# Gate and up of each expert as two runs of 256 columns, with the combine's fetch and the scaling of keys moved

## The edit

In the experts' stage, every expert but 16 now runs as expert 0 did (`one_of`): all eight chunks of the unit that lies first in the ring, 256 columns to a matmul, and its slot released; the transpose of the hidden rows before; then the other unit, and its slot released. TensorE waits for each unit by itself.

The reads of the experts' rows and of the gate row (`Combine.fetch`) are issued by ScalarE at the end of the experts' stage, into a room that outlives the stage (`handed`, with `mix`), and no longer at the start of the next stage. The projection of layer 1 runs norm(0) before the second tile's combination. Its neighbourhood keys are scaled on VectorE, just before VectorE's last copy of the products, and the sums for them come before the rotation of the latent keys. The wait for the stored raw modulation rows moves from ScalarE to VectorE, and further buffers of other stages lie in the new rooms with the same contents.

```diff
 
     def sb(self, ctx, name, shape, dt=F32):
         return ctx.enter_context(self.nc.sbuf_tensor(name, shape, dt))
+
+    def room(self, first, *sizes):
+
+
+        flat = self.handed[:, first:first + int(np.prod(sizes))]
+        names = [f"n{i}" for i in range(len(sizes))]
+        return flat.rearrange(f"p ({' '.join(names)}) -> p {' '.join(names)}", **dict(zip(names, sizes)))
 
     def counter(self, name):
         if name not in self.counters:
...
         elif n == 2:
             dve.wait_ge(self.tile_rstd.sem, self.tile_rstd.at(4))
             self.scale(dve, v, self.k_heads, self.stat["k"], odd.g_heads[:, 1, :], self.scaled)
+            self.sum(dve, 10, 13)
             self.rotate(dve, self.k_heads[:, 2:4, :, MLA_NOPE:], self.straight_k(), 1)
-            self.sum(dve, 10, 13)
             dve.wait_ge(self.tile_rstd.sem, self.tile_rstd.at(6))
             self.scale(dve, v, self.nq, self.stat["nq"], odd.g_nat[:, 0, :], self.scaled)
+
+    def scale_keys(self, dve):
+
+
+        dve.wait_ge(self.tile_rstd.sem, self.tile_rstd.at(8))
+        self.scale(dve, self.T.nc.vector, self.nk, self.stat["nk"], self.odd.g_nat[:, 1, :], self.scaled)
 
     def pool(self, pool):
         T, g, z, odd = self.T, self.T.nc.gpsimd, self.z, self.odd
...
                 ins.then_inc(self.product.sem, self.product.adds(1))
 
 
+def handed_rooms(T):
+
+
+    flat = T.handed[:, :]
+    rows = [a.rearrange("p (t d) -> p t d", t=NT) for a in (flat[:, 0:NT * D], T.mix[:, :, :].rearrange("p c t -> p (c t)"))]
+    return rows, flat[:, NT * D:].rearrange("p (a d) -> p a d", a=2)
+
+
 class Combine:
...
             T.counter(n) for n in ("gate_in", "combine_weighted", "dve_done", "combine_added"))
         self.fetched = [T.counter(f"fetched{t}") for t in range(NT)]
 
-    def load_gate(self, sp):
+    def fetch(self, act):
         T = self.T
-        sp.dma_start(self.gate[:, :, :], spread(T.mod_dram[self.l, :, 5 * D:6 * D])).then_inc(
-            self.gate_in.sem, self.gate_in.adds(16))
-
-    def fetch(self, act):
-        by_tile = self.T.y_dram.rearrange("(a k t p) n -> p k t a n", a=2, k=2, p=P)
+        by_tile = T.y_dram.rearrange("(a k t p) n -> p k t a n", a=2, k=2, p=P)
         for t in range(NT):
             for k in range(2):
                 act.dma_start(self.rows[k][:, t, :].rearrange("p (a n) -> p a n", a=2), by_tile[:, k, t, :, :]).then_inc(
                     self.fetched[t].sem, self.fetched[t].adds(16))
+            if t == 0:
+                act.dma_start(self.gate, spread(T.mod_dram[self.l, :, 5 * D:6 * D])).then_inc(
+                    self.gate_in.sem, self.gate_in.adds(16))
 
     def wait_fetched(self, engine, t):
-        engine.wait_ge(self.fetched[t].sem, self.fetched[t].at(32))
+        engine.wait_ge(self.fetched[t].sem, self.fetched[t].at(0))
 
     def weigh(self, act, t):
         self.wait_fetched(act, t)
...
                     continue
                 at = order[n] * 512
                 cols = min(512, total - at)
+                if l and parity and e == n_units * NT - 1:
+                    front.scale_keys(engine)
                 if t < NT - 1:
                     engine.wait_ge(product.sem, product.at(n * (NT - 1) + t + 1))
                 else:
...
                     sp.dma_start(columns[:, :, g, :],
                                   T.mod_dram[l, g, 0:2 * D].rearrange("(k p c) -> p k c", k=2, c=KC)).then_inc(
                                       loads.sem, loads.adds(16))
-                combine.load_gate(sp)
                 front.load(sp)
                 for t in range(NT):
                     combine.wait_fetched(sp, t)
...
                                accum_out=stat[:, t:t + 1]).then_inc(squares.sem, squares.adds(1))
 
             if combine:
-                combine.fetch(act)
                 combine.weigh(act, 0)
                 combine.weigh(act, 1)
                 square(0)
...
                 store_states(T, sp, state_stored)
                 sp.wait_ge(state_stored.sem, state_stored.at(32))
             own_in = T.counter("own_weights_in")
-            for part in range(3):
-                sp.dma_start(own_w[:, part, :].rearrange("p (c n) -> p c n", c=KC if part < 2 else FF // P),
+            for part, room in enumerate((own_w[:, 0, :], own_w[:, 1, :], T.room(0, UNIT))):
+                sp.dma_start(room.rearrange("p (c n) -> p c n", c=KC if part < 2 else FF // P),
                              T.expert_source(l, APART, part)).then_inc(own_in.sem, own_in.adds(16))
             T.load_until(sp, first + 2 + RING)
...
         hid_turned, hid_out = T.counter("hid_turned"), T.counter("hid_turned_out")
 
         over = Overflow(T, ctx, l, plan)
+        combine = Combine(T, l, plan, *handed_rooms(T))
         o = {n: T.counter(f"o{l}_{n}") for n in ("turn", "x", "idx", "index_read", "y_seen", "x_seen", "w", "down_w", "turned", "xT", "gate",
                                                 "sig", "silu", "hidden", "hid_turned", "hidT", "down", "y", "stored")}
         block = ctx.enter_context(nc.Block())
...
             over.count(pe)
             for e in range(N_EXP + 1):
                 s = e % 2
-                if e == 0:
-                    pe.wait_ge(turned_out.sem, turned_out.at(1))
-                    for u in (first, first + 1):
-                        pe.wait_ge(T.landing(u), T.landed_at(u))
-                        one_of(pe, T.ring[:, u % RING, :], xT[:, 0, :], 1, T.units[u][3]).then_inc(
-                            T.unit_used.sem, T.unit_used.adds(1))
+                if e < N_EXP:
+                    pe.wait_ge(turned_out.sem, turned_out.at(e + 1))
+                in_turn = e < N_EXP and e != APART
+                if in_turn:
+                    u = gate_unit(e)
+                    pe.wait_ge(T.landing(u), T.landed_at(u))
+                    one_of(pe, T.ring[:, u % RING, :], xT[:, s, :], 1 + s, T.units[u][3]).then_inc(
+                        T.unit_used.sem, T.unit_used.adds(1))
                 elif e < N_EXP:
-                    pe.wait_ge(turned_out.sem, turned_out.at(e + 1))
                     if e != APART:
                         u = gate_unit(e)
                         slot = u % RING
...
                         pe.wait_ge(T.landing(u), T.landed_at(u))
                         pe.wait_ge(T.landing(u + 1), T.landed_at(u + 1))
                     else:
-                        weights = both(own_w[:, 0:2, :])
+                        weights = both(own_w)
                         pe.wait_ge(own_in.sem, own_in.at(0))
                     gate_up(pe, weights, xT[:, s, :], 1 + s, range(0, KC // 2))
                 if e >= 1:
                     pe.wait_ge(hidden.sem, hidden.at(e))
                     turn_hidden(pe).then_inc(hid_turned.sem, hid_turned.adds(1))
-                if 1 <= e < N_EXP:
+                if in_turn:
+                    pe.wait_ge(T.landing(u + 1), T.landed_at(u + 1))
+                    one_of(pe, T.ring[:, (u + 1) % RING, :], xT[:, s, :], 1 + s, T.units[u + 1][3]).then_inc(
+                        T.unit_used.sem, T.unit_used.adds(1))
+                elif e < N_EXP:
                     ins = gate_up(pe, weights, xT[:, s, :], 1 + s, range(KC // 2, KC))
                     if e != APART:
                         ins.then_inc(T.unit_used.sem, T.unit_used.adds(2))
...
                         pe.wait_ge(T.landing(d), T.landed_at(d))
                         down(pe, as_down(T.ring[:, d % RING, :]), 4 + (e - 1) % 2).then_inc(T.unit_used.sem, T.unit_used.adds(1))
                     else:
-                        down(pe, as_down(own_w[:, 2, :]), 4 + (e - 1) % 2).then_inc(own_used.sem, own_used.adds(1))
+                        down(pe, as_down(T.room(0, UNIT)), 4 + (e - 1) % 2).then_inc(own_used.sem, own_used.adds(1))
                 if e == 1:
                     over.table(pe)
             pe.wait_ge(y_out.sem, y_out.at(N_EXP))
...
                 act.sem_inc(o["turn"].sem, 1)
 
             each_extra(act, extra)
+            if l == 0:
+                act.wait_ge(odd_rows.stored.sem, odd_rows.stored.at(64))
+            combine.fetch(act)
 
         @block.vector
         def _(dve):
...
 def stage_final(T, plan):
     nc, O = T.nc, T.O
     with ExitStack() as ctx:
-        rows, gate = T.sb(ctx, "last_rows", [P, 2, NT, D]), T.sb(ctx, "last_gate", [P, 2, D])
-        combine = Combine(T, 1, plan, (rows[:, 0], rows[:, 1]), gate)
+        combine = Combine(T, 1, plan, *handed_rooms(T))
         stored = T.counter("stored_act")
         block = ctx.enter_context(nc.Block())
 
         @block.sync
         def _(sp):
-            combine.load_gate(sp)
             for t in range(NT):
                 sp.wait_ge(combine.added.sem, combine.added.at(t + 1))
                 out = O["y_sample"][0, (t - 1) * P:t * P, :] if t else O["y_prompt"][0]
...
 
         @block.scalar
         def _(act):
-            combine.fetch(act)
             for t in range(NT):
```

(55 more changed lines are left out.)

## The program it belongs to

```python
def run(args):                                  # one block of tokens of one expert
    xb, e = args
    return (jax.nn.silu(xb @ w_gate[e]) * (xb @ w_up[e])) @ w_down[e]

ybuf = lax.map(run, (xbuf, block_e)).reshape(cap, Dm)
y = ybuf[dest] * weight.reshape(M)[order][:, None].astype(xt.dtype)
return jnp.zeros_like(xt).at[tok].add(y)
...
nk = rmsnorm(nk.reshape(B, T, NAT_HEADS, HEAD_DIM), P['nat_k_g'][j])   # keys, layer 1
```

## The kernel as it stood

| what | value |
|---|---|
| time, median of 3 | 1654.1 us (1648.0 to 1654.24) |
| the profiled execution's own time | 1655.84 us |
| span of that profile | 1654.0 us |
| PE busy | 1378.5 us (83%) |
| DVE, ACT, POOL busy | 506.3, 258.1, 326.1 us |
| DMA, mean over the span | 314 GB/s |
| granted TensorE clock, mean | 0.919 |

### Profiler output for the unedited kernel

The page is one execution under the profiler, slowest core; times in us unless marked ns, Lnnn a source line. Parts: engine busy times, 40 slices in busy tenths (PEclk is TensorE's granted clock), DMA queues, the critical chain, the costliest instruction groups (busy, mean ns, idle before and its releaser), DMA issues. The chain is left out here.

```text
span 1654.0 us, 17631 instructions
## 1 busy us (share of the span) xinstructions
PE 1378.5 (83%) x7152; PEld 617.1 (37%) x7152; DVE 506.3 (31%) x1015; ACT 258.1 (16%) x620; POOL 326.1 (20%) x353
## 2 busy tenths in 40 slices
PE   3999778879888899888847988897988889979982
PEld 3544567354232233222313445445322323323220
DVE  1135326234222222222223365423322212312213
ACT  1110322121000000000002315412100001100001
POOL 2020630101131213131000265500111011111100
PEclk8999999879999999999978999997999999989986
DMA  9722989637999999999978230053999999999993
GB/s 340 293 93 96 334 304 403 233 152 294 425 424 424 425 422 411 420 420 422 418 266 275 91 116 14 1 183 146 364 425 425 425 426 416 413 425 424 423 394 146
DMA packets 103355, 519.11 MB, mean 314 GB/s; under 512 B 26229, under 2 KB 31253, under 8 KB 78569
## 3 DMA queue, kind: packets, MB, share of 16 engines
q1 hardware_dynamic: 83256, 491.51, 73.5%
q0 software_dynamic: 11680, 13.24, 2.4%
q10 hardware_dynamic: 8336, 13.22, 2.2%
HBM read 515.96 MB, written 22.89 MB: 326 GB/s over the span
## 5 line engine op out<-in xcount | busy, mean ns | idle before, releaser
L2384 PE MATMUL ps<-ring,e_xT 128*64 128x512 f32 x1920 | 501.6, 666 | 107.1 <-DMA ring<-in_moe_w_up 105.8
L2384 PEld LDWEIGHTS ps<-ring,e_xT 128*64 128x64 f32 x1920 | 146.5, 145 | 405.6 <-issue 396.5
L2399 PE MATMUL ps<-ring,e_hidT 128*64 128x512 f32 x992 | 226.4, 598 | 0.9 <-ACT e_hidT L2547 0.9
L2441 POOL DMA_INDIRECT expert_rows<-e_y,plan_table x64 | 64.9, 1015 | 745.2 <-DVE e_y L2582 745.2
L2591 DVE TENSOR_SCALAR e_sig<-e_sig 128x256 f32<-128x256 f32 x64 | 19.4, 303 | 628.2 <-ACT e_sig L2552 628.2
L1038 PE MATMUL ps<-ring,hT 128*128 128x512 f32 (+1 forms) x288 | 117.7, 570 | 3.4 <-ACT hT L274 1.9
L2547 ACT COPY e_hidT<-ps 128x256 f32<-128x256 f32 x64 | 23.8, 372 | 601.2 <-PE ps L2391 601.2
L2593 DVE RECIPROCAL e_sig<-e_sig 128x256 f32<-128x256 f32 x64 | 112.2, 1753 | 2.2
L2399 PEld LDWEIGHTS ps<-ring,e_hidT 128*64 128x64 f32 x992 | 65.8, 136 | 115.9 <-issue 107.5
L2141 PE MATMUL ps<-ring,mixT 128*128 128x512 f32 x192 | 86.5, 610 | 1.7 <-PEq L1551 0.9
L1038 PE MATMUL ps<-ring,odd_hT 128*128 128x512 f32 (+1 forms) x192 | 82.6, 590 | 4.7 <-DVE odd_hT L278 4.7
(11 more groups left out here) (347 smaller groups left out, 1258.6 us busy)
## 6 DMA issues: line engine op xcount, KB each, us to landing
ring<-in_moe_w_gate SPq DMA_DIRECT2D x62, 2048.0 KB, 16.6
ring<-in_moe_w_up SPq DMA_DIRECT2D x62, 2048.0 KB, 20.9
ring<-in_moe_w_down SPq DMA_DIRECT2D x62, 2048.0 KB, 22.2
ring<-in_ada_w SPq DMA_DIRECT2D x24, 2048.0 KB, 13.5
ring<-in_even_w_in SPq DMA_DIRECT2D x5, 2048.0 KB, 19.2
ring<-in_odd_w_in SPq DMA_DIRECT2D x3, 2048.0 KB, 20.5
ring<-in_even_w_out SPq DMA_DIRECT2D x2, 2048.0 KB, 20.3
own_w<-in_moe_w_gate SPq DMA_DIRECT2D x2, 2048.0 KB, 8.5
```

The lines of the kernel that those rows point to most:

```text
L2384: ins = nc.tensor.matmul(T.ps[f * BLK:(f + 1) * BLK, bank, :].rearrange("p (s q k) -> p s q k", s=2, k=2), mine, weights[:, :, c, :].rearr ...
L2399: ins = nc.tensor.matmul(T.ps[n * BLK:(n + 1) * BLK, bank, :], mine, weights[:, j, n * HALF:(n + 1) * HALF], start=(j == 0), stop=(j == FC ...
L2441: nc.gpsimd.indirect_dma_start(out=T.y_dram, out_offset=plan.targets(done), in_=y[:, done % 2, :], in_offset=None, bounds_check=4 * TOK - ...
```

## A guess before measuring

The prediction took the experts' stages to be bound by fetching weights, with gains only at edges. Start 6, end 7, early fetch 6 with norm(0) first under 1, and keys 4 were summed to 23 us: 1654 - 23 = 1631 us, range 1621 to 1643.

## Measured

The edit saved 1.2% of the run time.

The changed kernel takes 1633.22 us (median of four runs, 1627.89 to 1635.75) against 1654.17 us for the kernel before: 20.95 us less. The ratio is 0.9877, with a 95% interval of 0.9854 to 0.9901. The profiled execution took 1631.86 us, with a span of 1630.0 us.

A forecast was written before the change was run, and what follows sets the result against it.

The forecast's parts named there:

- The middle gives nothing: Steady part of the experts' stages: bound by fetching weights at DMA share 1.00, so a different TensorE order gives nothing.
- Start of a stage: First slots of each experts' stage: gate released by itself refills the queue before it runs dry; 3 us per layer, 6 us.
- End of a stage: Last expert: half of the pair's 7.6 us is done when up lands; 3.5 us in each layer, 7 us.
- Early fetch: Last store to first weighing: rows fetched by ScalarE ahead of the barrier save perhaps 3 us, twice: 6 us.
- norm(0) first: Projection of layer 1, norm(0) ahead of the second tile's combination: adds a gain of under 1 us.
- Keys: End of layer 1's projection: scaling on VectorE, with the sums earlier, instead of GpSimd's late second scaling saves about 4 us.
- The strongest case against: Experts' stages: doubled weight loads or a lower clock make TensorE set the pace, about 1662 us; slower by over 0.5%: 0.02.

## Looking back

### Why the prediction was right

The main cause of the 20.95 us is the edges of the two experts' stages: taking gate and up of one expert after the other, each slot released by itself, is about half of the gain. With only that undone the kernel took 1644.65 us (ratio 0.9941 and not 0.9877, 10.6 us slower). The fetch of the experts' rows at the end of their stage (1642.39 us with only it undone, 8.1 us) and the neighbourhood keys scaled on VectorE (1639.16 us, 6.3 us) are the rest. The three add up to 25 us, more than the whole; each is known to a few microseconds only, and by the traces they are 8.6, 6.8 and 4.8 us, together 20.2.

**The middle gives nothing.** The prediction held that a stage bound by fetching weights, at a DMA share of 1.00, gains from a new order on TensorE at its edges alone. This was right. With experts 0 to 5 and 31 in turn and the others as pairs, the kernel took 1634.09 us against 1633.22. The change kept the granted clock at 0.99 in the middle of the stage, where the mixed kernel had 0.96, and the stage took as long.

**Start of a stage, 3 us in each layer.** The forecast was that with gate released by itself the queue no longer runs dry. The issues of a stage's first down and of the gate behind it moved as forecast (9.4 us apart before, 5.2 after, in layer 1), and this gate lands 4.7 us behind the down where it was 8.4. In layer 0 the stretch from the first fetch to the last landing shrank by 3.4 us. In layer 1 it shrank by 1.4 us: the first 24 units fetched in the stage had landed 3.1 us sooner, while the other 63 took 327.0 us where they took 325.3 us before. The forecast took the pace of the middle as fixed; it isn't to 0.5%, and why is open. With the pairs put back for experts 1 to 29, and only the end in turn, the kernel took 1638.75 us, 5.5 us more; the two stretches in its trace are 2.9 and 0.2 us longer.

**End of a stage, 3.5 us in each layer.** The forecast was that half of the last pair's 7.6 us is done before up lands. From the last landing to the last store it took 7.6 and 8.9 us before, 5.3 and 5.3 after: 2.3 and 3.6 us. With the pairs put back the two tails are 7.6 and 7.8 us, so the order's share is 2.3 and 2.5 us and not 3.5. The other 1.1 us of layer 1 is the clock's: before, the granted clock was at its lower level in the last pair, whose first 16 matmuls took 5.08 us where they otherwise take 3.8. The reason why it isn't all of half the pair is that the last down must wait for its own weights, which land about 10 us behind up; before, it started 2.4 and 3.7 us after that landing, when the hidden rows were ready, and after, 0.1 us after it. In layer 0 some of this was given back: the last store is issued while the two units prefetched for the next layer are still on their way (after, they land 0.3 and 5.9 us behind it; before, 2.1 us ahead of it and 3.5 us behind), and its packets end 5.0 us after its issue and not 3.3 us. With the pairs put back and all else as after, the units land 2.3 us ahead of the store and 3.3 us behind it, and from the store to the first weighing it takes 10.2 and not 11.9 us: of the 2.3 us won in layer 0, 1.3 are lost again by the first matmuls. In the Trainium skill, "DMA: Bandwidth & Descriptors", section "Queues, rings and completion order", an engine of DMA takes turns between the queues that have work for it, packet by packet. The trace agrees in so far as the store is slower with more of the weights' queue beside it.

**Early fetch, 6 us for both, and under 1 us for norm(0) first.** Norm(0) is the first tile's norm, which the change puts ahead of the second tile's combination. From last store to first weighing the trace has 2.2 and 5.6 us less. Of this 0.8 us is lost again before the next matmuls, and 2.2 us before the last addition, since the second tile's rows now arrive after VectorE is done with the first. With the fetch alone put back to the next stage's start, the trace is 6.8 us longer over these stretches. Norm(0) first is the one term with the wrong sign, and the 0.8 us between the layers are its: it holds back ScalarE's square of the second tile, which stands in front of its copies. With only the old order put back the matmuls start 0.8 us sooner after the weighing (16.2 and not 17.0 us), and the whole took 1632.8 us, no measurable difference.

**Keys, 4 us.** From VectorE's last copy of the products to the next stage's first transpose it took 5.1 us before and 0.3 after, 4.8 us less. The forecast left a little of the scaling on the path; in fact all of it fits into VectorE's wait for the last product. With the keys on GpSimd again, the 5.1 us were back.

**The strongest case against.** It was that twice as many weight loads show, or the clock falls. Neither happened: gate and up of an expert take 7.69 us in 256 columns against 7.65 us in 512, and the clock rose.

The sum of 23 us against 20.95 measured is thus made of a start that was sized 6 us and is 4.8, an end that was 7 and is 5.9, a fetch that with norm(0) was 6 to 7 and nets 4.9, the 1.3 us given back behind the end of layer 0 counted in, and keys that were 4 and are 4.8: together 20.4 us. The mechanisms were right but for norm(0). That the sum came out so near is in part luck: 1.1 us of the end is a fall of the clock in the kernel before, and the keys, sized too small, make up for some of what the others were sized too large.

### What to carry to other kernels

In a stretch that is bound by transfers, look at its two ends: how soon the first buffer comes free, and how much work is left behind the last landing. Releasing each buffer of a pair by itself, and doing the half whose data came first while the other is on its way, shortens both; in the middle it is worth nothing, even where it makes the engine look much better. A lower granted clock, too, cost nothing in the middle, but 1.1 us where it fell on the last expert's matmuls. When work is put first in an engine's order, ask what stands behind it for a second engine, and in what order that engine takes its own work.

### What the runs showed of the hardware

- A better granted clock was worth nothing in a stretch that waits for transfers: from layer 1's first fetch to its last landing it was at its lower level for 3 us in one kernel and 41 us in another, and the stretch took 454.3 and 453.3 us. In layer 1's attention, output and router, where the weights' transfers mostly don't fill the DMA engines, the time went with the clock: 29.8 us at the lower level went with 164.1 us and 51.8 us with 172.0 us, with six traces in order between them, some 0.36 us of time for each microsecond.
- How long a saturated stage takes goes slightly with the order of requests: the last 63 units of layer 1's stage took 324.9 to 325.5 us in the four kernels whose middle takes pairs, 327.0 us in all four whose middle takes them in turn. In layer 0 it was the other way round by 0.2 to 0.5 us. This isn't explained.
- The power of the 24 sums per partition for the neighbourhood keys took 4.28 us on GpSimd in the kernel after and 5.66 us with the keys back on GpSimd and the sums behind the rotation, more than the two scalings of 1536 elements on VectorE together (3.5 us).
- A store of one expert's rows, issued while 2 MB transfers were on their way, had its last packets 5.0 us after its issue with the two transfers landing 0.3 and 5.9 us behind it, and 3.3 us with them landing 2.1 us ahead and 3.5 us behind.
